# Router logits with the router's weights stationary in four column groups, and one more product to sum the parts

**Profiler page.** One profiled execution on the slowest core, in us unless ns is written; L12 is line 12 of the kernel. 1 busy time (PEld: TensorE's weight loads), 2 busy tenths in 40 slices (PEclk: granted clock), 3 DMA queues, 4 the chain that ended last, 5 costly groups with the idle time before them and its releaser, 6 DMA issues.

```text
span 2048.1 us, 25419 instructions
## 1 busy us (share of the span) xinstructions
PE 1943.5 (95%) x10113; PEld 1290.9 (63%) x10113; DVE 881.5 (43%) x1758; ACT 515.7 (25%) x910; POOL 135.5 (7%) x194
## 2 busy tenths in 40 slices
PE   6999999999999998999889999999999999999995
PEld 3787776667766785333457777756677678843333
DVE  3255235544444666111183553354444356741116
ACT  1342124233321001111143422243334210101112
POOL 2000000000010002000130010000000100020001
PEclk9999999999999999999999999999999999999998
DMA  9691112323244426998752111133322422488984
GB/s 371 225 323 52 49 52 93 126 96 125 89 180 153 159 95 244 340 378 323 260 205 92 62 55 62 32 113 106 132 87 95 153 82 93 147 311 326 354 331 175
DMA packets 138566, 345.56 MB, mean 169 GB/s; under 512 B 10368, under 2 KB 82608, under 8 KB 128784
## 3 DMA queue, kind: packets, MB, share of 16 engines
q1 hardware_dynamic: 110992, 248.97, 34.6%
q0 software_dynamic: 20832, 72.23, 9.6%
q10 hardware_dynamic: 6624, 22.70, 2.7%
HBM read 286.39 MB, written 60.10 MB: 169 GB/s over the span
## 4 chain that ended last, share of the span: by engine, by line
PE 81%; DVE 7%; DMA 7%; ACT 2%; issue 1%; POOL 1%; SPq 0%; DVEq 0%; ACTq 0%; POOLq 0%
PE PS L1091 76%; PE PS L1095 4%; DMA store<-in_expert_w_up_dram 4%; DMA ar<-in_ada_w_dram 1%; DVE ar L1902 1%; ACT ar L1636 1%; DMA mg<-rows_h,idxi 1%; DMA store<-rows,posi 1%; DVE xr L1902 1%; PE PS L636 1%; DVE mg L1902 0%; ACT store L1636 0%; POOL rows L1063 0%; ACT xr L1636 0%; DVE ar L2124 0%
## 5 line engine op out<-in xcount | busy, mean ns | idle before, releaser
L1091 PE MATMUL PS<-store 128*128 128x320 f32 (+2 forms) x3360 | 882.6, 422 | 11.8 <-ACT ar L1636 3.9
L1091 PEld LDWEIGHTS PS<-store 128*128 128x128 f32 (+1 forms) x3360 | 623.0, 188 | 246.3 <-issue 27.5
L1091 PE MATMUL PS<-store,mg 128*64 (+2 forms) x2152 | 504.1, 541 | 22.1 <-DMA store<-in_expert_w_up_dram 13.8
L1091 PEld LDWEIGHTS PS<-store,mg 128*64 128x64 f32 (+1 forms) x2152 | 234.7, 156 | 240.6 <-issue 217.1
L1636 ACT ACTIVATE ar<-PS 128x640 f32<-128x640 f32 (+5 forms) x143 | 90.7, 663 | 373.4 <-PE PS L1091 180.2
L1636 ACT ACTIVATE xr<-PS 128x320 f32<-128x320 f32 (+1 forms) x156 | 63.8, 414 | 419.6 <-PE PS L1091 419.5
L1902 DVE TENSOR_TENSOR mg<-PS,mg 128x256 f32<-128x256 f32 x33 | 14.0, 424 | 324.3 <-ACT mg L1636 324.3
L1902 DVE TENSOR_TENSOR store<-store 128x512 f32<-128x512 f32 (+1 forms) x168 | 118.3, 727 | 79.7 <-PE PS L1091 75.9
L1902 DVE TENSOR_TENSOR xr<-PS,xr 128x320 f32<-128x320 f32 x96 | 44.7, 487 | 179.2 <-ACT xr L1636 161.9
L1636 ACT ACT_TABLE_LOAD x78 | 100.1, 1283 | 1.4
L1636 ACT ACTIVATE mg<-PS 128x256 f32<-128x256 f32 x66 | 25.4, 384 | 246.6 <-PE PS L1091 228.7
(11 more groups left out here) (260 smaller groups left out, 1630.8 us busy)
## 6 DMA issues: line engine op xcount, KB each, us to landing
store<-in_w_in_dram SPq DMA_DIRECT2D x50, 1024.0 KB, 5.9
store<-in_ada_w_dram SPq DMA_DIRECT2D x43, 1024.0 KB, 5.2
store<-in_expert_w_gate_dram SPq DMA_DIRECT2D x33, 1024.0 KB, 8.5
store<-in_expert_w_up_dram SPq DMA_DIRECT2D x33, 1024.0 KB, 10.7
store<-in_expert_w_down_dram SPq DMA_DIRECT2D x33, 1024.0 KB, 5.7
rows<-const POOLq DMA_DIRECT2D x2, 8960.0 KB, 35.8
rows<-ar ACTq DMA_DIRECT2D x33, 512.0 KB, 9.1
mg<-rows SPq DMA_DIRECT2D x27, 512.0 KB, 12.2
```

Source lines behind the costliest of these rows:

```text
L1091: return nc.tensor.matmul(out, lhsT, rhs, start=start, stop=stop, skip_group_check=True)
```

**Starting point.**

- median of 3 runs: 2051.52 us (2049.94 to 2057.04)
- profiled execution, its own time: 2050.32 us
- its span in the profile: 2048.1 us
- granted TensorE clock, mean: 0.983
- PE (matmul) busy: 1943.5 us, 95% of the span
- PEld (weight load) busy: 1290.9 us, 63%
- DVE (VectorE) busy: 881.5 us, 43%
- ACT (ScalarE) busy: 515.7 us, 25%
- chain that ended last: PE, DVE, DMA: 81%, 7%, 7%

**Task.**

```python
def hier_moe(h, rg_w, rg_b, re_w, re_b, w_gate, w_up, w_down):
    t = h.reshape(T, D)
    g_prob = jax.nn.softmax((t @ rg_w + rg_b).astype(F32), axis=-1)
    g_p, g_i = lax.top_k(g_prob, 1)
    e_logits = (t @ re_w + re_b).astype(F32).reshape(T, N_GROUPS, EXPERTS_PER_GROUP)
    e_prob = jax.nn.softmax(e_logits[rows, g_i[:, 0]], axis=-1)
    e_p, e_i = lax.top_k(e_prob, TOP_K_IN_GROUP)
    ...

# in trunk_layer
    y = jnp.sum(gates * proj, axis=2) @ lp["w_out"]
    x = layer_norm(alpha * x + gt_a * y, lp["ln1_g"], lp["ln1_b"])
    h2 = x * (1 + sc_m) + sh_m
    y2 = hier_moe(h2, ...)
```

**Modification.** The eight products of a tile are turned round: 32 columns of router weights (20 of use, the rest the next chunk's weights or zeros) are stationary, the transposed h2 with its 128 tokens moves, and chunk k goes to column group k % 4, that is to the PSUM partitions from 32 (k % 4) on. This gives four partial sums, each with logits on partitions and tokens on columns. It is a new job "lp". VectorE copies the 128 x 128 block from PSUM to SBUF, and one more product (job "lg", now with that block stationary and a constant 128 x 20 selection matrix "quads" moving) sums the four parts and turns them back. `router_order` is new, the loop of VectorE follows it from another place, and three small integer tiles are laid into one.

```diff
@@ def router_order(t):
     turned = [("h2T", t - 1, h) for h in range(2)]
     if t < T:
-        return turned + ([("lg", t - 2)] if t >= 2 else [])
-    return turned[0:1] + [("lg", T - 2)] + turned[1:2] + [("lg", T - 1)]
+        return turned + ([("lg", t - 3)] if t >= 3 else []) + ([("lp", t - 2)] if t >= 2 else [])
+    return [("lg", T - 3), ("lp", T - 2)] + turned + [("lg", T - 2), ("lp", T - 1), ("lg", T - 1)]
...
+    put("quads", r % 32 == np.arange(LOGITS)[None, :])
...
-        rw = sb("rw", KD * LOGITS)
+        rw = sb("rw", KD * LOGITS + 32 - LOGITS)
...
+        whole = ctx.enter_context(nc.sbuf_tensor("whole", [P, DIRECT + 10 + TILES + 2], I32))
+        idxi, posi, exi = whole[:, 0:DIRECT], whole[:, DIRECT:DIRECT + 10], whole[:, DIRECT + 10:DIRECT + 10 + TILES + 2]
+        parts_of = [ar[:, 10304 + P * i:10304 + P * (i + 1)] for i in range(2)]
...
@@ GpSimd, at the start
+                pool.memset(rw[:, KD * LOGITS:KD * LOGITS + 32 - LOGITS], 0.0)
...
@@ TensorE, def router_step(key):
+                    elif key[0] == "lg":
+                        t = key[1]
+                        ps = on.wait_slot(pe, key)
+                        on.wait_moved(pe, ("lp", t))
+                        last = mm(ps[:, 0:LOGITS], parts_of[t % 2], cst("quads"), True, True)
                     else:
                         t = key[1]
                         ps = on.wait_slot(pe, key)
                         for k in range(KD):
                             if k % 4 == 0:
                                 on.wait_moved(pe, ("h2T", t, k // 4))
-                            last = mm(ps[:, 0:LOGITS], h3[:, k, P * t:P * (t + 1)], rw[:, LOGITS * k:LOGITS * (k + 1)], k == 0, k == KD - 1)
+                            last = mm(ps[32 * (k % 4):32 * (k % 4) + 32, 0:P], rw[:, LOGITS * k:LOGITS * k + 32], h3[:, k, P * t:P * (t + 1)],
+                                      k < 4, k >= 4)
...
@@ VectorE
+                def parts_moved(t):
+                    ps = on.wait_filled(dve, ("lp", t))
+                    if t >= 2:
+                        on.wait_filled(dve, ("lg", t - 2))
+                    moved(V.tensor_copy(parts_of[t % 2], ps[:, 0:P]))
+
+                def routed(t):
+                    for key in router_order(t):
+                        if key[0] == "lp":
+                            parts_moved(key[1])
+                        if key[0] == "lg":
+                            logits_moved(key[1])
...
@@ VectorE, loop over t, behind both halves of h2
                     step(V.tensor_scalar(st[:, 30 + t:31 + t], st[:, 50 + t:51 + t], ALPHA, None, ALU.mult))
+                    routed(t)
                     if t < T - 1:
                         residual(t)
                     if t == 0 and l < DEPTH - 1:
                         next_modulation()
-                    for key in router_order(t):
-                        if key[0] == "lg":
-                            logits_moved(key[1])
-                for key in router_order(T):
-                    if key[0] == "lg":
-                        logits_moved(key[1])
+                routed(T)
                 on.wait_moved(dve, ("lg", T - 1))
```

More of the change, by code:

```diff
@@ L295 @@
 for _name, _width in (("ident", P), ("pick", 3), ("ones", P), ("before", P), ("gla_mask", 2 * P), ("att_mask", 7 * P), ("swap", P),
-                      ("cos", 4 * P), ("sin", 4 * P), ("run", TOK), ("eps", 1), ("fresh", T * NE), ("slot", P), ("ids", T + 1)):
+                      ("cos", 4 * P), ("sin", 4 * P), ("run", TOK), ("eps", 1), ("quads", LOGITS), ("fresh", T * NE), ("slot", P), ("ids", T + 1)):
     CONST[_name] = (_at, _width)
@@ L446, in build_program @@
         ids = sb("ids", T + 1, BF16)
-        idxi = ctx.enter_context(nc.sbuf_tensor("idxi", [P, DIRECT], I32))
+        whole = ctx.enter_context(nc.sbuf_tensor("whole", [P, DIRECT + 10 + TILES + 2], I32))
+        idxi, posi, exi = whole[:, 0:DIRECT], whole[:, DIRECT:DIRECT + 10], whole[:, DIRECT + 10:DIRECT + 10 + TILES + 2]
         seat = [ar[:, 9984:9984 + HALF].bitcast(BF16)] + [ar[:, 10304 + TOK * (i % 2):10304 + TOK * (i % 2 + 1)].bitcast(BF16) for i in range(DIRECT - 1)]
+        parts_of = [ar[:, 10304 + P * i:10304 + P * (i + 1)] for i in range(2)]
         gain2 = [beside[:, D * c:D * (c + 1)] for c in range(2)]
         shift2 = [ar[:, 9984:9984 + D], bcB[:, 2, :]]
-        posi = ctx.enter_context(nc.sbuf_tensor("posi", [P, 10], I32))
-        exi = ctx.enter_context(nc.sbuf_tensor("exi", [P, TILES + 2], I32))
         assert at <= 9984, at
@@ L963, in router_loads @@
             def router_loads(l):
-                rw3 = rw[:, :].rearrange("p (k c) -> p k c", k=KD)
+                rw3 = rw[:, 0:KD * LOGITS].rearrange("p (k c) -> p k c", k=KD)
                 yield rw3[:, :, 0:NG], A["router_group_w"][l, :, :].rearrange("(p k) c -> p k c", p=P)
```

**Outcome.** The kernel needs nearly the same time, 0.44% more.

The changed kernel takes 2059.1 us (median of 6 runs, 2056.27 to 2061.29) against 2050.93 us before (median of 6): the ratio is 1.0044, 95% interval 1.0029 to 1.0058, so it is slower by about 8 to 9 us. The profiled execution took 2058.6 us, with a span of 2056.8 us for 2048.1 us before. Busy times hardly differ (PE 1935.4 us for 1943.5, DVE 883.7 for 881.5): TensorE has less to do and the kernel takes longer.

The account below looks back on a forecast made before the run. TensorE bounds the router stage until its last y product, then a VectorE, ScalarE, TensorE chain; per layer +1.0 us plus 3 us for the clock, two layers +8, one absorbed: +7 us, 2058.5 us, range 2050.5 to 2063.5.

Parts of the forecast that it names:

- The sum for a layer: Router stage of each layer: +1.0 us net at full clock and another 3 us for the lowered clock.
- The products, "two at a time": Logits products of a tile in four column groups: only two overlap, so 0.95 us a tile, where they took 1.71 us.
- What the stages before the last y give back: One lg and two lp stages ahead of the last y product: about 1.4 us a layer saved.
- The end of the stage: From the end of h2 to the last logits addition: 5.8 us at full clock, where it was 3.4 us.
- 3 us more for a clock at 1.2 GHz: From lg(2) to the transposes, after TensorE idles 4 to 5 us: the clock is down, costing another 3 us a layer.
- One microsecond absorbed by the experts' waits for weights: Experts behind the router stages: their waits for weights absorb about one of the +8 us from two layers.
- The strongest way to a faster kernel: Router stage: four groups overlap fully (0.43 us a tile), clock stays up, 0.7 us back a layer, 2050 us; faster 0.06.

**Why the prediction was right.**

The prediction was 2058.5 us with a range from 2050.5 to 2063.5 and the larger chance on slower; 2059.1 us came, for 2050.93 before. The main cause is the one it named: at the end of each router stage the new order asks TensorE for the summing product of an earlier tile, and that product waits for a copy which VectorE makes only behind the last h2. The work that TensorE used to do under VectorE's (the logits products of a tile, twelve fillers, half of the last transposes) then follows it in series: 8.03 us from the end of h2 to the last addition of logits for 3.37 us before in the first layer, and the stage longer by 4.1 us in the second as well. With the last transposes put back ahead of that product and nothing else changed, the stretch took 3.92 us and the kernel 2052.83 us, a ratio of 1.0013 to the kernel before where the whole change has 1.0044.

**The sum for a layer was +4.0 us, and the router stage, from the second tile's transposes to the last addition of logits, grew by 4.04 and 4.08 us.** That is closer than its terms were: it gave the stages ahead 0.8 us too much and the end of the stage 0.8 us too much, and that these two cancel is luck.

- *The products, "two at a time", 0.95 us a tile*: mis-sized, 0.57 us was measured. The reasoning was that the two halves of a float32 product share a column group and so hold each other up. But in the y products 64 records of 256 moving columns take 13.90 us, 0.217 us each, so 16 records of 128 columns one by one would take about 1.7 us. In four column groups they take 0.57 us, so about three are under way at any time. The Trainium skill, "TensorE: Matmul & The Clock Gate", section "Part 3: Packing small matmuls — row/col tiling", gives 2.38 times for three column groups; by that rule more than two run at once, and the trace agrees, with 3.0 times for four (16 times 0.107 us over 0.57 us).
- *What the stages before the last y give back, 1.4 us* (its own terms add up to 1.3): 0.58 us was measured, for a reason that the prediction missed. With the partial sums as a job of their own there are four jobs behind the y blocks of the fourth tile instead of three. The four PSUM slots go round by job, and the first block of the last tile's y now needs the slot of a transpose that ScalarE empties only behind a square root, which waits for statistics. TensorE stopped for 1.25 us ahead of that block. With ScalarE's two moves put ahead of the square root the stop was gone, and the stretch up to the transposes behind the last y was 1.90 us shorter than before the change. The gain from the column groups was there, and it went into this stop.
- *The end of the stage, 5.8 us at full clock from the end of h2 to the last addition, and 3 us more for a clock at 1.2 GHz*: 8.8 us in all, for the 8.03 us that came. The granted clock was 0.50 from 772 to 776 us, behind 5 us of idling. With 42 fillers in that gap it stayed at 1.00, and the steps from the first late product to the transposes took 2.17 us for 4.15 us: the clock's share there is 2.0 us, a third less than predicted. In that run the whole stretch took 6.76 us, 0.9 us of it because the fillers themselves came in the way, so 5.9 us at full clock: the 5.8 us were well sized.
- *One microsecond absorbed by the experts' waits for weights*: not seen. The two stages are 8.12 us longer and the span is 8.7 us longer; TensorE waits for the experts' "up" weights 7.0 us for 7.2 in the first layer and 8.6 us for 6.6 in the second.

**The strongest way to a faster kernel** was that four groups overlap fully and the clock stays up. The first half nearly came true (0.57 us for the 0.43 that it supposed), the second did not. It would not have sufficed either: with fillers that kept the clock at 1.00 the stage took 45.28 us, and without the 0.9 us that these cost still 1.9 us more than the 42.47 us before. The order is what loses: with the products of before in the new order the kernel took 2066.69 us, ratio 1.0093, so the column groups save some 4.6 us a layer there, and the order loses more than they save. With order and slot both mended the kernel is level with the one before (1.0002, 0.9991 to 1.0013). Its first router stage is 1.90 us ahead of the old one at the end of h2 and loses 2.32 us behind it (5.69 us for 3.37), where TensorE twice waits 0.51 us for a copy by VectorE that the old kernel did not have, and where the granted clock was 0.50 from 772 us on.

What stays open: with the order alone put back the two stages were as long as before to 0.2 us, yet the kernel was 0.13% slower (2.8 us). Its profiled execution is 4.1 us longer than that of the kernel before: 0.9 us of that lie ahead of the first stage, 0.2 in the two stages, 2.7 between them, in the experts and the next mixers, and 0.4 behind the second. Which wait makes them wasn't isolated, and the executions of that kernel alone differ by more (2048.54 to 2054.02 us).

**What to carry to other kernels.**

When a step is split in two with a copy on another engine between them, read the order from the last item on: each wait for that copy must stand behind all the work that doesn't need it, or the tail becomes a chain in series. Count the jobs as well as the microseconds: one more job in a ring of four buffers moved a wait to a buffer that another engine frees late, and took a gain of over a microsecond. And price the clock in any stretch where TensorE would wait for some microseconds: here, with the order and the slot both mended, the stage up to the last h2 became 1.30 us shorter than with the order alone, and what follows it took 1.77 us longer at the lower clock.

**What the runs showed of the hardware that was not expected.**

- Float32 products of 32 stationary columns in four column groups overlap by about three: 16 records of 128 columns in 0.57 us at full clock and in 1.01 us at half, though both records of a product go to the same group.
- The granted clock fell without any long gap. With twelve fillers issued at 769.23, a chain of small products behind them ran at a granted clock of 1.00 (3.92 us). Issued at 766.40, with the same work behind them and no idle stretch of TensorE longer than 1.29 us, they were followed by one at 0.50 (5.69 us).
- With no work on TensorE since 767.7 us the granted clock was still 1.00 over 768 to 770 us and 0.57 over 770 to 772 us. With the products of before in the new order TensorE worked until 769.0 us, and yet the clock was 0.71 over 769 to 770 us and 0.50 over 770 to 771 us. In the changed kernel it was back at 1.00 over 778 to 780 us; TensorE had worked without a pause from 772.66 to 778.1 us.
